# Running sequences' state products split into fours between steps of blocks 9 and 0, and their Conformer sum moved to a group's start

**Profiler page.** The page is one execution under the profiler, slowest core; times in us unless marked ns, Lnnn a source line. Parts: engine busy times, 40 slices in busy tenths (PEclk is TensorE's granted clock), DMA queues, the critical chain, the costliest instruction groups (busy, mean ns, idle before and its releaser), DMA issues. The chain is left out here.

```text
span 1608.7 us, 26062 instructions
## 1 busy us (share of the span) xinstructions
PE 1380.1 (86%) x8619; PEld 1221.1 (76%) x8619; DVE 1180.0 (73%) x1661; ACT 813.0 (51%) x1427; POOL 217.3 (14%) x342
## 2 busy tenths in 40 slices
PE   4989899998999989999892899997259999999980
PEld 4988888888888888988871899975147777787860
DVE  4457987888788788886876445533549999999964
ACT  4353554535536255363532232322038999999961
POOL 0011030211202112030120000000220111111112
PEclk9889999999999899998985999998569999999995
DMA  6141724426144251532704724311179999999936
GB/s 188 41 125 55 188 61 120 113 90 164 46 138 108 82 159 53 144 101 90 197 14 155 217 68 156 116 52 62 68 287 359 372 364 370 368 379 363 372 126 235
DMA packets 191548, 272.03 MB, mean 169 GB/s; under 512 B 15947, under 2 KB 154421, under 8 KB 175076
## 3 DMA queue, kind: packets, MB, share of 16 engines
q1 hardware_dynamic: 178492, 246.14, 46.0%
q0 software_dynamic: 9968, 18.25, 3.3%
q10 hardware_dynamic: 3040, 7.03, 1.2%
HBM read 238.47 MB, written 50.26 MB: 179 GB/s over the span
## 5 line engine op out<-in xcount | busy, mean ns | idle before, releaser
L868 PE MATMUL pu<-xh,wh 128*128 128x304 f32 (+1 forms) x1280 | 294.7, 313 | 31.2 <-DVE wl L237 29.1
L868 PE MATMUL pu<-xl,wh 128*128 128x304 f32 (+1 forms) x1280 | 281.8, 303 | 0.0
L868 PE MATMUL pu<-xh,wl 128*128 128x304 f32 (+1 forms) x1280 | 281.1, 302 | 0.0
L868 PEld LDWEIGHTS pu<-xh,wh 128*128 128x128 f32 x1280 | 209.9, 202 | 46.8 <-DVE wl L237 35.9
L868 PEld LDWEIGHTS pu<-xl,wh 128*128 128x128 f32 x1280 | 210.0, 201 | 0.0
L868 PEld LDWEIGHTS pu<-xh,wl 128*128 128x128 f32 x1280 | 208.3, 200 | 0.0
L1003 DVE SCALAR_TENSOR_TENSOR cacc<-a_p,gc,cacc 128x528 f32<-128x528 f32 x232 | 188.3, 812 | 5.8
L2187 DVE TENSOR_TENSOR W13l<-W,W13h 128x1024 fp32r<-128x1024 f32 x160 | 185.0, 1218 | 9.2 <-ACT W13h L2135 4.9
L526 ACT ACTIVATE wh<-ring 128x1024 fp32r<-128x1024 f32 x80 | 84.5, 1056 | 208.7 <-PE pu L868 204.7
L2135 ACT ACTIVATE W13h<-W 128x1024 fp32r<-128x1024 f32 x160 | 156.3, 1065 | 4.6 <-DMA W<-in_exp_w 4.6
L2094 PE MATMUL eh<-W13h,xch 128*128 128x512 f32 x320 | 130.9, 409 | 12.9 <-DVE xcl L2187 8.0
(11 more groups left out here) (409 smaller groups left out, 2642.9 us busy)
## 6 DMA issues: line engine op xcount, KB each, us to landing
W<-in_exp_w SPq DMA_DIRECT2D x120, 1024.0 KB, 7.4
ring<-in_w_in SPq DMA_DIRECT2D x80, 512.0 KB, 4.1
stage<-decay_rows SPq DMA_DIRECT2D x8, 1120.0 KB, 6.6
x<-in_state_ssm SPq DMA_DIRECT2D x16, 512.0 KB, 6.4
out_new_ssm_sample<-x SPq DMA_DIRECT2D x16, 512.0 KB, 5.3
wraw<-in_ssm_out_w SPq DMA_DIRECT2D x8, 1024.0 KB, 6.9
Ed<-decay_rows SPq DMA_DIRECT2D x32, 140.0 KB, 6.7
gates<-gbuf ACTq DMA_DIRECT2D x16, 280.0 KB, 2.1
```

The lines of the kernel that those rows point to most:

```text
L868: last = pe.matmul(u_cols(r, a, b), w[:, k % RING, j, :], x[:, j, a:b], start=(j == 0 and n == 0), stop=(j == KD - 1 and n == 2))
```

**Timings so far.**

| what | value |
|---|---|
| time, median of 3 runs | 1611.89 us (1610.47 to 1615.87) |
| the profiled execution: its time, its span | 1610.44 us, 1608.7 us |
| the 8 groups | up to about 867 us of the span |
| one group | about 99 us |
| in the group from 441 to 540 us: PE, DVE, ACT busy | 92.62, 80.81, 46.12 us of 99 |
| mean granted TensorE clock there, over the span | 0.93, 0.916 |
| PE in blocks (L868), all groups: idle before, mostly for `wl` (L237) | 31.2 us |
| one Conformer tap on VectorE (L1003, x232) | 0.81 us |

**Task.**

```python
a_full = concatenate([conf_buf, a], axis=1)          # 30 old rows + new ones
a = causal_dwconv(a_full, conf_dw_w, conf_dw_b)      # 31 taps over time, per channel

def ssd_chunk(h, x, dt, A, bm, cm):                  # running sequences: one chunk of 4 tokens
    ...
    y = einsum('btsgh,bsghp->btghp', w, x)
    y = y + einsum('btgn,bghpn->btghp', cm, h) * exp(cum)[..., None]      # the old state's part
    h_new = exp(cum[:, -1])[..., None, None] * h + einsum('bsgh,bsgn,bsghp->bghpn', tail, bm, x)
    return h_new, y
```

**Patch.** The 32 sample products leave the last chunk's `stage2` and become four calls of eight products (`samples`), set between steps of block 9. Of the four sums for the new states, 0 stands before the last step of block 9 and 1 behind the block; 2 and 3 stand between steps of the next group's block 0. On VectorE the updates of `h0` follow: 0 and 1 at the group's end, 2 and 3 at the start of the next. The Conformer sum of the running sequences (`conf_samples`) moves from the middle of the first half of the next group to its start and uses `cv` as scratch in place of `ybuf`; two trailing taps move ahead of the first state-space convolution. After the last group, the Conformer sum and seven taps come before `scaled`.

```diff
@@ scalar engine @@
                     evac(q)
+                    if q == 2 and not is_first:
+                        act.wait_ge(s_csum, g)
@@ tensor engine @@
+            def states_added(g, r):
+                pe.wait_ge(s_Bblk, g + 1)
+                if r < 2:
+                    pe.wait_ge(s_h0tev, 4 * g + r + 3)
+                else:
+                    pe.wait_ge(s_hnew, 4 * g + r)
+                i, q = r // 2, r % 2
+                pe.matmul(turn[r % 2][:, :], xtl[0:SAMP, 1, 2 * i:2 * i + 2, :],
+                          Bblk[:, 4 * q:4 * q + 4, :], start=True, stop=True).then_inc(s_hs, 1)
...
-                    if ci == 0:
-                        pe.wait_ge(s_h0tev, 4 * g + 4)
-                        for i in range(2):
-                            for b in range(NSAMP):
-                                last = pe.matmul(pC[:, P * i + TSAMP * b:P * i + TSAMP * b + TSAMP],
-                                                 h0T[:, i, b, :], cv[:, 3, TSAMP * b:TSAMP * b + TSAMP],
-                                                 start=True, stop=True)
...
+                def samples(r):
+                    i, q = r // 2, r % 2
+                    pe.wait_ge(s_h0tev, 4 * g + r + 1)
+                    if r == 0:
+                        pe.wait_ge(s_y, 6 * g + 6)
+                    for b in range(4 * q, 4 * q + 4):
+                        c = P * i + TSAMP * b
+                        last = pe.matmul(pC[:, c:c + TSAMP], h0T[:, i, b, :], cv[:, 3, TSAMP * b:TSAMP * b + TSAMP],
+                                         start=True, stop=True)
+                    if r == 3:
+                        last.then_inc(s_pe2, 1)
...
-                block(0)
                 if is_first:
+                    block(0)
...
                 else:
+                    block(0, 0, 4)
+                    states_added(g - 1, 2)
+                    block(0, 4, 6)
+                    states_added(g - 1, 3)
+                    block(0, 6)
                     closing(g - 1)
...
-                block(9, (0,))
+                block(9, 0, 2)
                 states_turned(2)
+                block(9, 2, 4)
                 states_turned(3)
+                samples(0)
+                block(9, 4, 5)
+                samples(1)
+                block(9, 5, 6)
                 stage2(5)
-                block(9, (1,))
-                for r in range(4):
-                    states_added(r)
+                samples(2)
+                block(9, 6, 7)
+                samples(3)
+                states_added(g, 0)
+                block(9, 7)
+                states_added(g, 1)
@@ vector engine @@
             def conf_samples(g):
-                    dve.wait_ge(s_yn, 2 * g + 2 + 1)
...
-                    prod = ybuf[:, :, :].rearrange("p i t -> p (i t)")[:, 0:SAMP * CK]
+                    prod = cv[:, 2:4, :].rearrange("p q t -> p (q t)")[:, 0:SAMP * CK]
...
+                    dve.sem_inc(s_csum, 1)
...
+                if not is_first:
+                    states_new(g - 1, (2, 3))
+                    conf_samples(g - 1)
                 trail(4)
...
                 split(g, 2)
+                trail(2)
                 dve.wait_ge(s_gc, g + 1)
                 dve.wait_ge(s_y, 6 * g + 1)
                 ssm_conv(0)
-                trail(2)
...
-                if not is_first:
-                    conf_samples(g - 1)
                 trail(2)
...
-                for r in range(4):
-                    dve.wait_ge(s_hs, 4 * g + r + 2)
-                    dve.wait_ge(s_h0t, 4 * g + 4)
...
+                if is_last:
+                    conf_samples(g)
+                    conf_taps(g, range(CK - TRAIL, CK - TRAIL + 2))
+                states_new(g, (0, 1))
                 if not is_last:
                     split(g + 1, 1)
...
             group(G - 1, is_last=True)
+            states_new(G - 1, (2, 3))
+            conf_taps(G - 1, range(CK - TRAIL + 2, CK - TRAIL + 7))
             scaled(G - 1)
-            conf_samples(G - 1)
-            conf_taps(G - 1, range(CK - TRAIL, CK))
+            conf_taps(G - 1, range(CK - TRAIL + 7, CK))
```

More of the change, by code:

```diff
@@ L213, in trunk @@
         s_cvs, s_ths, s_sum, s_root = map(sem, ("s_cvs", "s_ths", "s_sum", "s_root"))
-        s_ds0, s_dsr, s_settled = sem("s_ds0"), sem("s_dsr"), sem("s_settled")
+        s_csum, s_ds0, s_dsr, s_settled = sem("s_csum"), sem("s_ds0"), sem("s_dsr"), sem("s_settled")
         c_dve, c_act, c_pool = map(sem, ("c_dve", "c_act", "c_pool"))
@@ L856, in free, with block @@
                     pe.wait_ge(s_ufree, U0 + max(r, 1))
-                def block(k, halves=(0, 1)):
+                def block(k, first=0, end=KD):
                     r = U_OF[k]
[L861 to L871, removed]
+                    if first == 0:
+                        free(r)
+                        low_done(pe, g, k)
+                    for j in range(first, end):
+                        for n, (w, x) in enumerate(((wh, xh), (wh, xl), (wl, xh))):
+                            for a, b in ((0, USPLIT), (USPLIT, T)):
+                                last = pe.matmul(u_cols(r, a, b), w[:, k % RING, j, :], x[:, j, a:b],
+                                                 start=(j == 0 and n == 0), stop=(j == KD - 1 and n == 2))
+                    if end == KD:
+                        last.then_inc(s_u, 1)
                 def stage1(j):
@@ L909, in stage2 @@
                                       start=True, stop=True)
-                    if ci == 0:
-                        pe.wait_ge(s_h0tev, 4 * g + 4)
-                        for i in range(2):
-                            for b in range(NSAMP):
-                                last = pe.matmul(pC[:, P * i + TSAMP * b:P * i + TSAMP * b + TSAMP],
-                                                 h0T[:, i, b, :], cv[:, 3, TSAMP * b:TSAMP * b + TSAMP],
-                                                 start=True, stop=True)
-                    else:
-                        last = pe.matmul(pC[:, 2 * P:4 * P], Tt[0:S, j % 2, 0, :], xtl[0:S, j % 2, :, :], start=True, stop=True)
-                    last.then_inc(s_pe2, 1)
+                    if ci:
+                        pe.matmul(pC[:, 2 * P:4 * P], Tt[0:S, j % 2, 0, :], xtl[0:S, j % 2, :, :], start=True,
+                                  stop=True).then_inc(s_pe2, 1)
+                def samples(r):
[9 more added lines that the diff above has]
+                        last.then_inc(s_pe2, 1)
                 def states_turned(r):
@@ L964, in group @@
                     pe.wait_ge(s_dect, 4)
-                block(6, (0,))
+                block(6, 0, 4)
                 stage1(0)
                 stage1(1)
-                block(6, (1,))
+                block(6, 4)
                 stage2(0)
                 stage1(2)
-                block(7, (0,))
+                block(7, 0, 4)
                 stage2(1)
                 stage1(3)
-                block(7, (1,))
+                block(7, 4)
                 stage2(2)
                 stage1(4)
-                block(8, (0,))
+                block(8, 0, 4)
                 stage2(3)
@@ L981, in group @@
                 states_turned(0)
-                block(8, (1,))
+                block(8, 4)
                 stage2(4)
                 states_turned(1)
-                block(9, (0,))
+                block(9, 0, 2)
                 states_turned(2)
+                block(9, 2, 4)
                 states_turned(3)
+                samples(0)
+                block(9, 4, 5)
+                samples(1)
+                block(9, 5, 6)
                 stage2(5)
-                block(9, (1,))
-                for r in range(4):
-                    states_added(r)
+                samples(2)
[4 more added lines that the diff above has]
+                states_added(g, 1)
             group(0, is_first=True)
@@ L995, in _ @@
                 group(g1 + 1)
+            for r in (2, 3):
+                states_added(G - 1, r)
             closing(G - 1)
@@ L1112, in conf_taps, with states_new @@
                             k.link(ins)
+            def states_new(g, rs):
+                for r in rs:
+                    dve.wait_ge(s_hs, 4 * g + r + 2)
+                    dve.wait_ge(s_h0t, 4 * g + 4)
+                    for b in range(4):
+                        bb, i = 4 * (r % 2) + b, r // 2
+                        last = stt(h0[:, i, bb, :], h0[:, i, bb, :],
+                                   Ed[:, i, TSAMP * bb + TSAMP - 1:TSAMP * bb + TSAMP],
+                                   turn[r % 2][:, P * b:P * b + P])
+                    last.then_inc(s_hnew, 1)
             def conf_samples(g):
-                    dve.wait_ge(s_yn, 2 * g + 2 + 1)
                     n = CK - 1 + TSAMP
```

**Estimate beforehand.** TensorE bounds from the step products on, VectorE from next block 0 to block 6's split; about 6 us a group (3.5 plus 2.4), 42 over seven group ends, plus 8 of tail, 50, less some 4 for sagging clock: 1566 us, range 1552 to 1588.

**Effect.** Run time stayed within half a per cent, down by 0.41%.

| | before | after |
|---|---|---|
| time, median | 1611.33 us (9 runs, 1609.13 to 1615.87) | 1604.7 us (9 runs, 1601.77 to 1608.97) |
| ratio, 95% interval | | 0.9959, 0.9946 to 0.9972 |
| first sample product of the last group | 826.91 us | 826.65 us |
| last Conformer tap of the trunk ends | 867.1 us | 860.6 us |
| mean length of the seven groups between (first sample product to the next) | 98.65 us | 98.73 us |

The kernel is 0.4% faster: 6.6 us, not 46. The two kernels stand level when the last group's sample products begin, so seven changed groups gave nothing that shows. 6.5 us lie behind it, in VectorE's last taps of the trunk. The two profiled executions took 1610.44 and 1601.77 us, the second the fastest of its nine, so they lie 8.7 us apart and not 6.6.

A forecast was written before the change was run, and what follows sets the result against it.

The forecast's parts named there:

- That the clock stays up once the sample products are mixed into block 9: Block 9: sample products in fours between its steps leave the clock up, taking about 2 us where 5.1 us passed.
- That block 0 starts at 538.6 us, about 7 us earlier, as the sums wait for nobody: Next group's start: block 0 begins at 538.6 for 545.8 us, about 7 us earlier, as sums wait for nobody.
- That the state sums take about 2.4 us: Around block 9 and block 0: the four state sums take about 2.4 us, where they took 5.96 us.
- That VectorE's split for block 2 comes about 3.5 us earlier: VectorE, next group: state updates, Conformer sum and four taps precede block 2's split, which comes only about 3.5 us earlier.
- That the stretch from this split to block 6 loses the Conformer sum's 2.4 us: VectorE, block 2's split to block 6's products: nearly no pause, and the Conformer sum leaves, gaining 2.4 us a group.
- That a longer queue on VectorE could hold up block 3: Adverse case only: VectorE's longer queue before block 2 delays blocks 2 and 3 by 3 us more.
- the way to the other side: Blocks 9 and 0 at half clock, about 3 us each, plus VectorE's queue: groups lose 3 us, 1630 us; slower 0.03.
- That the tail gives about 8 us: After the last group: VectorE's tail loses the Conformer sum and seven taps of 0.8 us, about 8 us.

The follow-up runs named there:

- The two kernels that leave work out: The changed kernel with one of each four sample products done, 1586.57 us; the changed kernel with each state sum 128 columns wide for 512, 1601.73 us.

**Why the prediction was wrong.**

It said 1566 us, range 1552 to 1588, and the kernel took 1604.7 for 1611.3: faster as forecast, but by a seventh of the gain.

**That the clock stays up once the sample products are mixed into block 9: failed, and with it most of the sum.** The clock did last through them: at 534 to 537 us it reads 1.00. But from 537 to 540 us it reads 0.57, and then 0.50 up to about 548 us. Block 0's first four steps take 5.8 us for the 3.1 of full clock, block 9's last step 1.7 for 0.8, the second of the state sums 2.07 us for 1.12. A group of the changed kernel is at half clock for 13.7 us, as the same group was before. With the products in one burst again and all else changed the kernel took 1601.0 us, so the mixing was worth nothing in this kernel. With each product on 128 columns for 4, and nothing else changed, the clock held through the products and the two sums behind them: in the changed kernel it was the thin products that pulled it down there. They need not be alone in it: with only 8 of the 32 products done the clock still fell, just as the second sum ended. The Trainium skill's page "TensorE: Matmul & The Clock Gate", in Part 1, says that the gate follows how busy the engine has been and names two states. The trace agrees as to the states: lasting stretches read 0.50 or 1.00, and what lies between are windows that hold a change. But it fell here while the profile showed PE busy throughout, 3.00 us of 3, so a full busy time in the profile is no sign that the clock will stay up.

**That block 0 starts at 538.6 us, about 7 us earlier, as the sums wait for nobody: failed for a second, independent reason.** It started at 542.07 us; counted from the group's first sample product that is 4.3 us earlier than before (11.7 us for 16.0). Block 0 waits for one free too many, that of block 9's PSUM rows. ScalarE reads those behind Square and a weight split, which follow VectorE's product, which needs the last sample product. The change sets that last product one step before the end of block 9, and the chain ends at 541.97 us; block 0 begins at 542.07. Before, four sums stood in this gap, to 545.84 us, and hid it. The wait stands in the kernel before and after (`U0 + max(r, 1)`), and the prediction followed TensorE's own queue only. Its 7 us is also more than its own terms give: about 2 us in block 9, and 5.96 less 2.4 for the sums, add up to 5.6. With both limits lifted, as told next, block 0 starts 9.6 us behind the first sample product, 6.3 earlier than before.

**The main cause: two limits that end in the same moment, either of which undoes the gain.** The 6.6 us that were measured are the tail's alone. The seven groups gave nothing, as TensorE was at half clock ahead of block 0 and, at the same time, block 0 had to wait for ScalarE. With the needless wait alone taken away the kernel took 1602.0 us, as PE was still at half clock. With the clock held by 128-column products alone it took 1603.3 us, as PE idled 2.09 us for ScalarE and the clock fell in that wait. With both edits it took 1577.35 us, with groups of 95.5 us for 98.9. So in the changed kernel 27 us were held back, and in six of seven groups none of it shows as PE idle time ahead of block 0. One thing stays open. The groups of quite different kernels take almost the same time, 98.9 to 99.0 us, and then 95.5, so something may also swallow small gains in a group; this was not tried.

**That the state sums take about 2.4 us: mis-sized.** At full clock a sum takes 1.05 us from its start to the next start. The two that now stand ahead of block 0 would take 2.1 us and all four 4.2; in the changed kernel the two took 3.5 (1.45 and 2.08), as the clock had fallen.

**That VectorE's split for block 2 comes about 3.5 us earlier: failed.** Counted from the group's first sample product it came 3.2 us later, at 28.4 us for 25.1 (before also had groups with 20.5 to 22.1). Block 0 started 4.3 us earlier, but the split followed 16.7 us behind it (542.07 to 558.75) for 9.2 (545.84 to 555.02). The last two state updates wait for sums inside block 0, which ran at half clock, and the Conformer sum and the four taps come behind them. So what VectorE gives back was put at 3.5 us and took 7.5; with both limits lifted it still took 5.0 (14.2 us from block 0 to the split).

**That the stretch from this split to block 6 loses the Conformer sum's 2.4 us: right.** It took 34.4 us for 37.4. These 3 us make up for the 3.2 lost ahead of it, and so the mean group is 98.73 us for 98.65.

**That a longer queue on VectorE could hold up block 3: it stood in the way to the other side alone, and it came.** Block 3 waits 2.79 us for its split, where before block 3 had not waited and block 4 for 1.66. Behind the wait the clock is down for 3.4 us, which at half speed costs about 1.7. The sum that gave 1566 us had no term for it.

**That the tail gives about 8 us: nearly right, and it is the whole measured gain as far as the runs can tell.** With only VectorE's order after the last group changed, the kernel took 1605.3 us, ratio 0.9965, where the change has 0.9959. The last tap of the trunk comes 6.5 us earlier in the change.

**The way to the other side that was named**, half clock in both blocks and a longer queue, was the right mechanism in the main, priced too high: 1630 us were named for it. Block 0 lost 2.7 us to it, but of block 9 only the last step ran slow (0.9 us). It cost the groups' gain and no more.

**What to carry to other kernels.**

When work is moved out of the way of a block, list every wait in front of that block, counts that are one too strict among them, and follow each through the other engines with the new times. A wait that was hidden behind the moved work takes its place. And work that runs at half clock can fill just the time that a wait would have taken, so that the profile shows the engine busy: two limits of equal length may have to be lifted together before either shows a gain, so a change that does nothing may be half of one that does much.

**What the runs showed of the hardware.**

- At full clock a sample product of 4 columns and one of 128 cost nearly the same: eight instructions took 0.95 us and 1.05 us. The wide ones kept the granted clock at 1.00 through them and the two sums behind, the thin ones did not.
- A wait of TensorE of 2.09 us (block 0, 128-column products) was followed by 6.8 us at half clock, one of 2.79 us (block 3, changed kernel) by 3.4 us, one of 2.80 us (block 3, wide products and the needless wait gone) by 6.8 us, and one of 2.79 us (block 3, products in one burst) by none. The same wait does not have the same price.
- The groups' lengths often take the same few values: 98.9 to 99.0 us in most groups of four kernels with quite different work at the group's end, 95.5 to 95.6 in most with both limits lifted, and 96.4 to 96.5, 99.5 and 101 mixed in the kernel before. Why they hold so still was not tried. The two kernels that leave work out spread more, from 95.7 to 99.7 us.
